# Projecting K once for two heads and making the duplicated layout with a permutation matmul

**Profiler page.** One profiled execution on the slowest core, in us unless ns is written; L12 is line 12 of the kernel. 1 busy time (PEld: TensorE's weight loads), 2 busy tenths in 40 slices (PEclk: granted clock), 3 DMA queues, 4 the chain that ended last, 5 costly groups with the idle time before them and its releaser, 6 DMA issues.

```text
span 8337.1 us, 92816 instructions; the slowest of 8 cores (8272.1 to 8337.1 us)
## 1 busy us (share of the span) xinstructions
PE 4198.7 (50%) x28594; PEld 3076.3 (37%) x28594; DVE 2730.7 (33%) x7615; ACT 2291.9 (27%) x5576; POOL 1025.3 (12%) x1010
## 2 busy tenths in 40 slices
PE   3444454444565444555444555444555455544444
PEld 1334343333344333344333344332344333333344
DVE  2554453443301444311444310344320244423210
ACT  0333332333401333410333420333430122214310
POOL 0111111001111100111000111100111100012211
PEclk9777676666677766678666678766677655555655
DMA  4998799555799745899665789755689877773499
GB/s 95 103 102 94 92 102 112 59 68 61 86 126 143 88 60 58 91 121 146 97 76 58 84 109 144 108 62 65 72 113 134 134 135 137 137 133 40 63 116 134
DMA packets 1844852, 824.90 MB, mean 99 GB/s; under 512 B 577120, under 2 KB 1838352, under 8 KB 1839632
## 3 DMA queue, kind: packets, MB, share of 16 engines
q0 software_dynamic: 1682272, 688.85, 71.6%
q1 hardware_dynamic: 158816, 128.86, 5.5%
q10 hardware_dynamic: 3280, 1.26, 0.1%
HBM read 1453.73 MB, written 61.53 MB: 182 GB/s over the span
## 4 chain that ended last, share of the span: by engine, by line
PE 31%; DMA 30%; DVE 18%; ACT 10%; issue 9%; DVEq 1%; SPq 0%; POOL 0%; ACTq 0%; POOLq 0%
DMA sb_wslot<-w_in 15%; PE bank L485 8%; DMA sb_wslot<-w_ssm 7%; DVE sb_xacc L530 4%; PE bank L493 4%; PE bank L671 3%; PE bank L962 3%; DMA sb_wslot<-w_out 3%; PE bank L998 2%; DMA scr<-sb_ynT 1%; ACT L451 1%; DMA conv_s<-sb_cstage 1%; PE bank L791 1%; DVE sb_MT L685 1%; ACT sb_xraw L506 1%
## 5 line engine op out<-in xcount | busy, mean ns | idle before, releaser
L131 POOL DMA_DIRECT2D sb_wslot<-w_in x645 | 737.8, 1148 | 5826.4 <-PE bank L493 1345.7
L485 PE MATMUL bank<-sb_hT,sb_wslot 128*128 128x256 bf16 (+1 forms) x8960 | 1213.3, 306 | 325.8 <-DMA sb_wslot<-w_in 288.1
L485 PEld LDWEIGHTS bank<-sb_hT,sb_wslot 128*128 128x128 bf16 x8960 | 971.4, 113 | 572.4 <-issue 382.1
L530 DVE SCALAR_TENSOR_TENSOR sb_xacc<-sb_xraw,sb_cw,sb_xacc 128x256 f32<-128x256 f32 (+1 forms) x1296 | 608.3, 469 | 138.3 <-DVE sb_xacc L530 2.7
L962 PE MATMUL bank<-sb_ynT,sb_wslot 128*128 128x256 bf16 (+1 forms) x2560 | 351.5, 313 | 293.4 <-DMA sb_wslot<-w_ssm 293.4
L671 PE MATMUL bank<-sb_rseg,sb_cst 128*128 128x512 f32 x256 | 234.3, 1071 | 359.3 <-DVE sb_xraw L502 196.4
L962 PEld LDWEIGHTS bank<-sb_ynT,sb_wslot 128*128 128x128 bf16 x2560 | 277.2, 118 | 367.5 <-issue 312.8
L1005 DVE TENSOR_TENSOR sb_sgs<-sb_sgs,bank 128x256 f32<-128x256 f32 (+1 forms) x40 | 15.8, 394 | 1184.4 <-PE bank L998 1130.9
L509 DVE COPY sb_carry<-sb_xraw 128x3 f32<-128x3 f32 x384 | 86.7, 226 | 960.0 <-ACT sb_xraw L506 960.0
L493 PE MATMUL bank<-sb_wslot,sb_hT 128*128 128x256 bf16 (+1 forms) x2576 | 339.1, 304 | 67.1 <-DVE sb_hT L476 45.2
L725 PE MATMUL bank<-sb_cst,sb_tc 128*128 128x128 f32 x288 | 78.2, 427 | 559.4 <-DVE sb_tc L721 559.4
(11 more groups left out here) (244 smaller groups left out, 7763.7 us busy)
## 6 DMA issues: line engine op xcount, KB each, us to landing
sb_wslot<-w_in POOLq DMA_DIRECT2D x384, 1024.0 KB, 12.2
sb_wslot<-w_in POOLq DMA_DIRECT2D x172, 512.0 KB, 12.3
sb_wslot<-w_ssm POOLq DMA_DIRECT2D x80, 1024.0 KB, 16.9
sb_wslot<-w_out POOLq DMA_DIRECT2D x40, 1024.0 KB, 14.8
sb_wslot<-w_attn POOLq DMA_DIRECT2D x32, 1024.0 KB, 14.3
ssm_s<-sb_state SPq DMA_DIRECT2D x128, 256.0 KB
sb_state<-sssm SPq DMA_DIRECT2D x96, 256.0 KB
sb_wslot<-w_in POOLq DMA_DIRECT2D x89, 256.0 KB, 7.0
```

Source lines behind the costliest of these rows:

```text
L131: ins = self.h.dma_start(out=out, in_=in_)
L485: pe.emit(lambda: nc.tensor.matmul(pb[:, 0:T], lhsT=wv[:, kk, ct * 128:(ct + 1) * 128], rhs=hT[:, kk, 0:T], start=(kk == 0), stop=(kk == 15)),
L530: dve.emit(lambda: nc.vector.scalar_tensor_tensor(out=xa, in0=xr[:, :, i:i + Lb], scalar=cw[:, ct_global, i:i + 1], in1=xa, op0=ALU.mult, ...
```

**Starting point.**

| | before |
|---|---|
| time, median of 3 runs | 8356.19 us |
| profiled execution, time and span | 8338.16 us, 8337.1 us |
| PE busy | 4198.7 us (50%) |
| DVE busy | 2730.7 us (33%) |
| ACT busy | 2291.9 us (27%) |
| POOL busy | 1025.3 us (12%) |
| chain that ended last | PE 31%, DMA 30%, DVE 18%, ACT 10%, issue 9% |
| granted TensorE clock, mean of a core | 0.685 to 0.688 |
| software DMA queue | 1682272 packets, 688.85 MB, 71.6% of 16 engines' span |

**Computes.**

```python
u = jnp.einsum('bld,de->ble', rmsnorm(x, norm_w), w_in)       # D_MODEL = 2048
q = u[..., OFF_Q:OFF_K].reshape(b, l, 8, 4, 64)
k = u[..., OFF_K:OFF_V].reshape(b, l, 8, 64)
v = u[..., OFF_V:OFF_GA].reshape(b, l, 8, 64)
...
s = jnp.einsum('...qhrd,...khd->...hrqk', q, k) * 64 ** -0.5 + bias   # window of 128
s = jnp.where(valid, s, -jnp.inf)
p = jnp.exp(s - m)
o = jnp.einsum('...hrqk,...khd->...qhrd', p / denom, v)       # denom includes the sink
o = o.reshape(b, l, 2048) * jax.nn.silu(g_attn)
```

**Change tried.** The slot holds the 128 columns of two K heads once, and beside them the 128 columns of V. One group of 16 matmuls gives K of both heads, head a in partitions 0 to 63 and head b in 64 to 127. A matmul with a permutation matrix swaps the halves and gives the second block of `KT`. Which block a query head reads now depends on its own half.

```diff
+    pswap = k.sb("pswap", [128, 128], BF16)
...
+    dve.emit(lambda: nc.vector.tensor_copy(out=pswap[:, 0:64], in_=cst[:, 0, 64:128]), r=[R("cst")], w=[R("pswap")])
+    dve.emit(lambda: nc.vector.tensor_copy(out=pswap[:, 64:128], in_=cst[:, 0, 0:64]), r=[R("cst")], w=[R("pswap")])
...
-            wsl, wreg, ex = wload_multi([
-                (w_in[:, ka:ka + 64], wview(16, 64, 0, 256)), (w_in[:, ka:ka + 64], wview(16, 64, 64, 256)),
-                (w_in[:, kb_:kb_ + 64], wview(16, 64, 128, 256)), (w_in[:, kb_:kb_ + 64], wview(16, 64, 192, 256))])
+            wsl, wreg, ex = wload_multi([(w_in[:, ka:ka + 128], wview(16, 128, 0, 256)),
+                                         (w_in[:, va:va + 128], wview(16, 128, 128, 256))])
             wait_extra(pe, ex)
             wv = wview(16, 256)(wsl)
             tlo = T - 128 if kv_only else 0
-            for a in range(2):
-                pb, rb = nb_()
-                for kk in range(16):
-                    pe.emit(lambda: nc.tensor.matmul(pb[:, 0:T - tlo], lhsT=wv[:, kk, a * 128:(a + 1) * 128],
-                                                     rhs=hT[:, kk, tlo:T], start=(kk == 0), stop=(kk == 15)),
-                            r=[wreg, R("hT")], w=[rb])
...
+            pb, rb = nb_()
+            for kk in range(16):
+                pe.emit(lambda: nc.tensor.matmul(pb[:, 0:T - tlo], lhsT=wv[:, kk, 0:128], rhs=hT[:, kk, tlo:T],
+                                                 start=(kk == 0), stop=(kk == 15)), r=[wreg, R("hT")], w=[rb])
+            if not kv_only:
+                for a_ in range(2):
+                    dve.emit(lambda: nc.vector.tensor_copy(out=KT[:, a_, 0:128], in_=kcar[:, 2 * jp + a_, :]),
...
+                act.emit(lambda: nc.scalar.copy(out=KT[:, 0, 128:128 + T], in_=pb[:, 0:T]), r=[rb], w=[R("KT")])
+                pb2, rb2 = nb_()
+                pe.emit(lambda: nc.tensor.matmul(pb2[:, 0:T], lhsT=pswap[:], rhs=KT[:, 0, 128:128 + T], start=True,
+                                                 stop=True), r=[R("pswap"), R("KT")], w=[rb2])
+                act.emit(lambda: nc.scalar.copy(out=KT[:, 1, 128:128 + T], in_=pb2[:, 0:T]), r=[rb2], w=[R("KT")])
...
+            else:
+                act.emit(lambda: nc.scalar.copy(out=kcar[:, 2 * jp, :], in_=pb[:, 0:128]), r=[rb], w=[R("kcar")])
+                pb2, rb2 = nb_()
+                pe.emit(lambda: nc.tensor.matmul(pb2[:, 0:128], lhsT=pswap[:], rhs=kcar[:, 2 * jp, :], start=True,
+                                                 stop=True), r=[R("pswap"), R("kcar")], w=[rb2])
+                act.emit(lambda: nc.scalar.copy(out=kcar[:, 2 * jp + 1, :], in_=pb2[:, 0:128]), r=[rb2],
+                         w=[R("kcar")])
...
-            wsl, wreg, _ = wload_multi([(w_in[:, va:va + 128], wview(16, 128))])
-            wv = wview(16, 128)(wsl)
...
-                                                     rhs=wv[:, kk, 0:128], start=(kk == 0), stop=(kk == 15)),
+                                                     rhs=wv[:, kk, 128:256], start=(kk == 0), stop=(kk == 15)),
...
-                                                 rhs=KT[base:base + 64, a, c * 128:c * 128 + 256], start=True,
+                                                 rhs=KT[base:base + 64, (a + base // 64) % 2, c * 128:c * 128 + 256], start=True,
```

More of the change, by code:

```diff
@@ L778, in attn_phase @@
         for jp in range(4):
-            ka = OFF_K + 64 * (2 * jp)
-            kb_ = ka + 64
+            ka = OFF_K + 128 * jp
             va = OFF_V + 128 * jp
-            wsl, wreg, ex = wload_multi([
-                (w_in[:, ka:ka + 64], wview(16, 64, 0, 256)), (w_in[:, ka:ka + 64], wview(16, 64, 64, 256)),
-                (w_in[:, kb_:kb_ + 64], wview(16, 64, 128, 256)), (w_in[:, kb_:kb_ + 64], wview(16, 64, 192, 256))])
+            wsl, wreg, ex = wload_multi([(w_in[:, ka:ka + 128], wview(16, 128, 0, 256)),
+                                         (w_in[:, va:va + 128], wview(16, 128, 128, 256))])
             wait_extra(pe, ex)
@@ L787, in attn_phase @@
             tlo = T - 128 if kv_only else 0
-            for a in range(2):
-                pb, rb = nb_()
-                for kk in range(16):
-                    pe.emit(lambda: nc.tensor.matmul(pb[:, 0:T - tlo], lhsT=wv[:, kk, a * 128:(a + 1) * 128],
-                                                     rhs=hT[:, kk, tlo:T], start=(kk == 0), stop=(kk == 15)),
-                            r=[wreg, R("hT")], w=[rb])
-                if not kv_only:
-                    dve.emit(lambda: nc.vector.tensor_copy(out=KT[:, a, 0:128], in_=kcar[:, 2 * jp + a, :]),
-                             r=[R("kcar")], w=[R("KT")])
-                    act.emit(lambda: nc.scalar.copy(out=KT[:, a, 128:128 + T], in_=pb[:, 0:T]), r=[rb], w=[R("KT")])
-                    dve.emit(lambda: nc.vector.tensor_copy(out=kcar[:, 2 * jp + a, :], in_=KT[:, a, T:T + 128]),
-                             r=[R("KT")], w=[R("kcar")])
-                else:
-                    act.emit(lambda: nc.scalar.copy(out=kcar[:, 2 * jp + a, :], in_=pb[:, 0:128]), r=[rb],
-                             w=[R("kcar")])
+            pb, rb = nb_()
@@ new lines, in attn_phase @@
+            for kk in range(16):
[4 more added lines that the diff above has]
+                    dve.emit(lambda: nc.vector.tensor_copy(out=KT[:, a_, 0:128], in_=kcar[:, 2 * jp + a_, :]),
+                             r=[R("kcar")], w=[R("KT")])
+                act.emit(lambda: nc.scalar.copy(out=KT[:, 0, 128:128 + T], in_=pb[:, 0:T]), r=[rb], w=[R("KT")])
[3 more added lines that the diff above has]
+                act.emit(lambda: nc.scalar.copy(out=KT[:, 1, 128:128 + T], in_=pb2[:, 0:T]), r=[rb2], w=[R("KT")])
+                for a_ in range(2):
+                    dve.emit(lambda: nc.vector.tensor_copy(out=kcar[:, 2 * jp + a_, :], in_=KT[:, a_, T:T + 128]),
+                             r=[R("KT")], w=[R("kcar")])
+            else:
[5 more added lines that the diff above has]
+                         w=[R("kcar")])
@@ L805, in attn_phase @@
                 for kk in range(16):
-                    pe.emit(lambda: nc.tensor.matmul(pbk[:, 0:256], lhsT=hT[:, kk, T - 128:T],
-                                                     rhs=wv[:, kk, 0:256], start=(kk == 0), stop=(kk == 15)),
+                    pe.emit(lambda: nc.tensor.matmul(pbk[:, 0:128], lhsT=hT[:, kk, T - 128:T],
+                                                     rhs=wv[:, kk, 0:128], start=(kk == 0), stop=(kk == 15)),
                             r=[wreg, R("hT")], w=[rbk])
[L809 to L812, removed]
-            wsl, wreg, _ = wload_multi([(w_in[:, va:va + 128], wview(16, 128))])
-            wv = wview(16, 128)(wsl)
+                act.emit(lambda: nc.scalar.copy(out=ktok[:, 128 * jp:128 * (jp + 1)], in_=pbk[:, 0:128]), r=[rbk],
+                         w=[R("ktok")])
             if not kv_only:
```

**After the run.** The edit saved 0.92% of the run time.

The changed kernel took 8260.9 us (median of 10 runs, 8253.48 to 8276.61) where the kernel before took 8335.3 us on the same chips: 74.4 us less, ratio 0.9908, 95% interval 0.9896 to 0.9921.

What follows compares the result with a forecast made beforehand. TensorE and the weight loads in turn were taken to bound the path where the change acts. 59 us from 16 main-phase pairs plus 15 us from the K and V pass, sum 74 us, gave 8282 us, 8 in 10 between 8235 and 8320.

Steps and rivals of the forecast that it cites:

- The exposed loads: Main attention phase, K to last gate projection: two loads exposed instead of three, stretch ends at 25.2 to 26.7 us against 30.9.
- the discount taken afterwards for queueing behind other cores' loads: Main-phase pairs: queueing may take part of the gain, so 3.7 us a pair is counted, 59 us for 16 pairs.
- The K matmuls and the permutation: Each main-phase pair: 16 of 32 K matmuls removed, 1.8 us less; serial copy, one matmul, two handoffs add about 1.0 us.
- The smaller transfers: Main attention phase: the unchanged head loop on DVE and ACT hides whatever is loaded meanwhile; no separate size given.
- The pass for K and V alone: Pass making only K and V, pairs 13.2 us apart: 5 us saved on three pairs, 15 us.
- the price of a smaller load: Pass making only K and V: one tile of K and V should cost about 8 us.

**Why the prediction came out right in the sum and not in its terms.**

**The cause.** Forecast were 8282 us, 8 times in 10 between 8235 and 8320, from a kernel before of 8356.19 us (3 runs) and a saving of 74; measured were 8260.9 against 8335.3 (10 runs). The changed kernel is 0.92% faster, 74.4 us, mainly because V shares K's slot. A pair then takes a slot of the three-slot ring five times, not six, so the second Q tile is already loaded when K starts and only two loads, not three, stand exposed behind K. Averaged over the cores and pairs, the way from the first K matmul to the head loop fell from 31.5 to 26.4 us, 81.0 us over 16 pairs. In the pair of the timelines 4.4 us went: 2.2 of waiting for loads (6.44 to 4.25), 1.4 of K's work, and 0.7 because the 64 matmuls behind the first wait took 8.95 us instead of 9.63. Four kernels bear on it (each ratio to the kernel before on its own chip):

| kernel | 16 stretches, us | ratio to before |
|---|---|---|
| before (K twice, V in its own slot) | 503.7 | 1 |
| K once, V in its own slot | 474.3 | 0.9987 (0.9966 to 1.0009) |
| K twice as before, V outside the ring | 457.7 | 0.9907 (0.9874 to 0.9941) |
| changed (K once, V in K's slot) | 422.7 | 0.9908 (0.9896 to 0.9921) |

Taking one slot away shortens the stretches by 46.0 us with the old K work and by 51.6 us with the new. K's new work (half of the matmuls, one transfer in place of four) shortens them by 29.4 us with six slots a pair and by 35.0 with five, so the slot is the greater part of the 81.0 us, and not all of it. In the total only the slot shows: without it the new K work gained nothing that can be measured, and with it and all of the old K work the gain is as large as the whole change's. That the totals are so clear-cut is in part the output phase: it took 1576.3 us in the first of these two and 1536.9 in the second, and 1580.5 in the changed kernel.

**The exposed loads.** The prediction said that two loads instead of three follow the K work, and that a pair's stretch would end 25.2 to 26.7 us in, against 30.9. The mechanism was right, and the pair it was worked out on came to 26.4 us. What failed is the discount taken afterwards for queueing behind other cores' loads, which cut these 4.2 to 5.7 us to 3.7 a pair, 59 us in all. The mean was 5.1 us a pair (81.0 us divided by 16), inside the range before the discount, so nothing of the discount showed.

**The K matmuls and the permutation.** The prediction set 1.8 us less for 16 matmuls and 1.0 us more for the copy, the matmul and the handoffs, 0.8 net. In the trace V begins 4.4 us after K's first matmul instead of 5.75, 1.4 net: the removed half took a little over 2 us here (2.38 us where it was put back), and of the chain PE shows 0.66 us idle and a matmul of 0.27 us. Putting the 16 matmuls back made the stretches 17.5 us longer (20.8 on another chip), as this says. It didn't make the kernel slower: 8277.04 us against 8290.41 on the same chip. So this term shortens its stage, and no run shows it in the total. (In the last tile the change also makes the 16 matmuls for the K rows that are written out 128 columns wide instead of 256; the stretches there fell by 5.35 us a pair, against 4.7 to 5.3 in the other three tiles, so this is small.)

**The smaller transfers.** With K's four transfers of 64 columns put back, the stretches were 5.5 us longer in sum and the short pass 6.8 us. For the most part they land under the head loop, as the prediction assumed for the main phase. The Trainium skill (DMA: Bandwidth & Descriptors, Specifications) asks for at least 512 B a transfer for full rate; a row of 64 float32 columns is 256 B. The short pass agrees in direction (33.7 us against 26.9), but two of the four transfers put back also bring additional bytes, so no run here separates size from volume.

**The pass for K and V alone.** The prediction took 5 us off each of three pairs, 15 us, by the price of a smaller load. It fell by 23.0 us (49.9 to 26.9). The sum didn't hold that with one slot a pair the three slots hold three pairs when the pass begins. Their K matmuls start at 1301.90, 1305.54 and 1308.10 us, and only the fourth pair waits, 10.24 us. With K once and V in its own slot the pass took 34.2 us: the new K work gives 15.7 us, about what was forecast, and the shared slot 7.3 more. (With the old K work and V outside the ring it took 35.3, so the slot alone was worth 14.6 there.)

**What was left out.** The output phase, which the change doesn't touch, took 26.0 us longer (1554.5 to 1580.5), and the prediction had no term for it. This is what hid the error of the other two: 81.0 + 23.0 in place of 59 + 15, and 26.0 given back; the other stages gave 7.1. It is one profile of each kernel, and the phase of one and the same kernel differs by 17.3 us between two chips. But the ratio was 0.9908 and, on another chip, 0.9909, a saving of 74 to 82 us, where the two stages that the change touches saved 104.0 in the profiles; so the runs too point to a part given back, and not only one profile. The saving of 74 was met to 0.4 us by errors that cancel, which is luck. (The mean of the cores fell by 85.0 us in the profiled executions; the measured time, that of the slowest core, by 74.4.)

**What stays open.** Why the output phase is slower isn't settled. That it depends on what goes before it is shown: on one chip it took 1597.8 us in the changed kernel and 1568.9 with 16 more matmuls in each pair whose result nobody reads. An obvious candidate is how two neighbouring cores meet in it. The Trainium skill (HBM Reference, Specifications (TRN2)) says that two cores share one memory domain's bandwidth; no run here varied the distance between them alone. Against it stands what the profiles show. The slower kernel has 35 to 39 us between neighbours in three of four tiles and the faster mostly 25 to 28, but in the first tile both have 25 to 27 us and the slower one still takes 8.7 us more (393.1 against 384.4). The one couple of the faster kernel that drifted to 36 us had the shortest output phase of its tile (375.3 us against 380.6 to 381.4). And the kernel before had 30 to 40 us with 1554.5 us, less than the 1580.5 of the changed one. So the distance goes with the kernel, and doesn't by itself explain the time. The clock doesn't either: on cores 0 to 3 the mean clock is alike in the two kernels on one chip (0.682 to 0.689 and 0.680 to 0.684) and the phase differs by as much there (1597.7 against 1569.6 us). In these two profiles there is both more idle time of PE in the phase (702.8 against 683.6 us, mean of the cores) and more busy time for the same matmuls (895.0 against 885.3).

**What to carry to other kernels.**

With a ring of few slots, count the slots that one round takes and ask which loads can be issued before the round starts: putting two small tiles in one slot was worth 46 to 52 us in 16 rounds here. Leaving out half of the matmuls of one of them shortened its stage by 17.5 to 20.8 us and showed nowhere in the total. Price a change in the stage where it acts, but then cut both spans into the same stages: a total that fits can hide two terms that are too small and a phase elsewhere that gives a quarter of it back (26.0 of 104.0 us). A shorter stage can be paid for in another one that nobody touched, so a saving of 20 us in one stage isn't yet a saving in the time. And an explanation that fits the means of two kernels should be tried tile by tile within each: here the distance between neighbouring cores fitted the means and failed in the first tile.

**What the runs showed that was not expected.**

Adding work made the kernel no slower, and slightly faster: 16 matmuls more in each of 20 pairs lengthened their own stage by 17.5 us and the short pass by 1.8, and the time was 8277.04 us against 8290.41 without them, all five runs of one below all five of the other (8268.77 to 8284.67, 8284.98 to 8296.55). Neighbouring cores run the same program from the start and still settle at a distance that was repeated on another chip: 34 to 39 us for the changed kernel after its first tile, in all couples of both profiles.
